# Small stages between single gathers: the schedule of a hybrid diffusion block on one core

## The chip, the core and the metric

The kernel runs on one core of a Trainium2 chip. The metric is the device time of one execution in microseconds (us). Engines that work here: PE (TensorE, matmuls), VectorE (DVE), ScalarE (ACT), GpSimd (POOL, which issues the gathers), SyncE (SP, which issues all other loads), and the 16 DMA engines.

## The reference

Two layers with a residual norm around each part, over 256 context tokens and 256 latent tokens of width 1024, all in float32. Only the latent stream is returned.

```python
# layer 0: convolution || attention (8 query heads, 2 key heads of 64), then PEER
# layer 1: bidirectional mLSTM (4 heads), then PEER.  Post-norm: x = LN(ALPHA * x + gate * y)
def block(xb):                        # PEER, 128 tokens at a time
    qh = (xb @ w_q).reshape(128, 8, 2, 128)
    s1 = jnp.einsum('thd,hkd->thk', qh[:, :, 0], sub_k1)
    s2 = jnp.einsum('thd,hkd->thk', qh[:, :, 1], sub_k2)
    v1, i1 = lax.top_k(s1, 16)
    v2, i2 = lax.top_k(s2, 16)
    sc, pos = lax.top_k(v1[..., :, None] + v2[..., None, :] as 256 candidates, 16)
    eid = take(i1[..., :, None] * 128 + i2[..., None, :], pos)
    g = jax.nn.softmax(sc, axis=-1)
    act = jax.nn.gelu(jnp.einsum('thed,td->the', u_tab[eid], xb))
    return jnp.einsum('the,thed->td', g * act, v_tab[eid])
```

Each token picks 8 heads x 16 = 128 of 16384 experts, and an expert is a row of 2 x 1024 floats (u and v). A tile of 128 tokens therefore needs 128 gathers of 128 rows of 8 KB, 1 MB each. Layer 0 does four tiles (context 0 and 1, latent 2 and 3), layer 1 the two latent tiles: 768 gathers.

## The kernel before

**A slot.** The gathers run through a ring of eight buffers (`RING`). GpSimd waits until PE has freed the buffer, and issues the next gather (line 624). When it has landed, VectorE multiplies the u half with the token's row and sums it (line 1364), ScalarE makes gelu of it (line 960), times the gate (963), times the identity matrix (968), and PE multiplies that diagonal matrix with the v half into a PSUM sum `expert_sum` (line 777), which frees the buffer. A group is eight slots, and 16 groups make a tile (`GPT`). VectorE copies the indices of a group 16 slots ahead (line 1351).

**Stages.** All else is cut into stages: `ln1`, `ln2` (norm, modulation and transposing of two tiles), `gate`, `val`, `q`, `kv`, `merge`, `mk`, `mv` and so on (a weight unit of 1 MB each, PE's line 648), `rope`, `sc` and `av` (scores and values of an attention head group), eight `conv` pieces of 8 taps for two of four channel blocks (line 1232), `chan` (norm of the convolution's output), `post` (the residual norm of two tiles, lines 1097 to 1108), eight router parts `r` (a unit of w_q, the keys' scores, and VectorE's top 16 of two score sets, lines 1268 to 1276), `picka` and `pickb` (the final top 16 and the expert numbers of four of eight heads, lines 1295 to 1345), `mod` and `msum` (the conditioning vectors of the next layer), and `close` (the residual norm of a tile behind its 128 slots).

**The order.** `order()` writes one list of stages and of runs of groups, `("experts", q, k)`. `spread(stages, groups)` shares the groups among the stages by `COST`; `first_experts` puts one group ahead of each router part and pick. Each engine walks this list in order and does its own share of each stage; nothing else decides who comes first on an engine. SP walks the plain list. For ScalarE and VectorE `sooner` (line 176) puts one group of slots ahead of the stages in which they only empty PE's banks (on VectorE the router too), so that they work on a group while PE does the stage; and it pulls `rope` (VectorE) and its square root `rroot` (ScalarE) ahead of the `mod` and `msum` that stand in front of them, and `head3` on VectorE ahead of the `mo` units. PE does a stage and then the groups behind it. Between the stages of the start (before the first slot) and of the middle (between slot 511 and slot 512, where the mLSTM runs) stand no slots.

**Waits.** PE's results go through six PSUM banks; a weight unit can be loaded when PE has finished the one three before it (`NW`). PE may start a tile's slots when VectorE has read the former sum (`sum_taken`). GpSimd's first gather of a layer waits for the first half pick.

Of the kernel before, what the change touches and what calls it, by code (L numbers as in the profile page):

```python
# [19 lines left out]
ALU = mybir.AluOpType  # L20
ACT = mybir.ActivationFunctionType
AX = mybir.AxisListType
# [21 lines left out]
HALF = PH // 2  # L44
# [20 lines left out]
CONV_PIECES = 8  # L65


def kind(name):

    return name if name in ("ln1", "ln2") else name.rstrip("0123456789")  # L70
# [11 lines left out]
def order():  # L82
# [3 lines left out]

    def mixer0(s):

        ready = [("ln1", 0, s)] + parts("gate", 2, 0, s) + parts("val", 2, 0, s)
        qs, conv = parts("q", 2, 0, s) + [("kv", 0, s)], parts("conv", CONV_PIECES, 0, s)  # L90
        sc, av = parts("sc", 4, 0, s), parts("av", 4, 0, s)
        if s == 1:
            heads = [st for pair in zip(sc, av) for st in pair]
            o = ready + [qs[0], conv[0], qs[1], conv[1], qs[2], ("rroot", 0, s), ("rope", 0, s)]
            for c in range(4):
                o += heads[2 * c:2 * c + 2] + [conv[2 + c]]
            o += conv[6:]
        else:

            mods = [mod_pairs(0, ks) for ks in ((4, 5), (6, 7), (8,), (9, 10), (11,))]  # L100
            o = ready + [st for pair in zip(conv[:3], qs) for st in pair] + [conv[3]] + mods[0] + [("rroot", 0, s), ("rope", 0, s)]
            o += [sc[0], av[0], sc[1], av[1], sc[2], av[2], sc[3], av[3]]
            for c in range(4):
                o += mods[1 + c] + [conv[4 + c]]
            o += [("msum", 0, MODS - 1)]
        o += [("chan", 0, s)] + parts("merge", 4, 0, s) + [("post", 0, s), ("ln2", 0, s)]
        return o + parts("r", 8, 0, s)[:4]

    def picks(t):
        return [(f"pick{x}{half}", t // 4, t) for half in range(2) for x in "ab"]  # L110

    walk = mod_pairs(0, (0, 1)) + [("norm", 0, 0)] + mod_pairs(0, (2, 3)) + [("msum", 0, 3)] + mixer0(0) + picks(0)[:2] + [("begin", 0, 0)]
    q = 0

    def experts(k):
        nonlocal q
        walk.append(("experts", q, k))
        q += k

    def spread(stages, groups):  # L120

        total, done, went = sum(COST[kind(st[0])] for st in stages), 0, 0
        for st in stages:
            walk.append(st)
            went += COST[kind(st[0])]
            k = round(went / total * groups) - done
            if k > 0:
                experts(k)
                done += k

    def first_experts(l, s, t):

        for st in parts("r", 8, l, s)[4:] + picks(t)[2:] + picks(t + 1):
# [1472 lines left out]
```

## Time and profile before

| | us |
|---|---|
| median of 3 runs (2904.62 to 2911.44) | 2909.51 |
| the profiled execution | 2907.38 |
| its span | 2905.5 |

| engine | busy | share of the span |
|---|---|---|
| PE | 2219.6 | 76% |
| VectorE | 1660.5 | 57% |
| POOL | 990.6 | 34% |
| ScalarE | 901.8 | 31% |
| gathers (software queue) | 805.36 MB | 66.9% of 16 engines |
| all other loads (hardware queue) | 150.61 MB | 13.6% of 16 engines |

The first gather is issued at 337 us, slot 511 ends at 1915, slot 512 is issued at 2218 and slot 767 ends at 2894. A busy share is an average over stretches with and without gathers; what a stage costs is to be read from the stretch in which it stands. A wait is shown with what ended it.

### The profile page before, as it was taken

How to read it: one execution, taken by the hardware profiler on the slowest of the kernel's cores; microseconds unless marked ns; L12 is line 12 of the kernel's file. 1: busy time of each engine (PE TensorE's matmuls, PEld its weight loads, DVE VectorE, ACT ScalarE, POOL GpSimd, SP SyncE). 2: the span in 40 equal slices, each digit the busy share in tenths (PEclk: the TensorE clock that was granted, in tenths of full speed). 3: DMA queues.
4: the chain of work that ended last, by engine and by line, in shares of the span. 5: the costliest groups of instructions: out<-in, count | busy, mean ns of one | idle time of the engine just before them, and what ended most of it. 6: DMA issues, size and time to landing. Idle time of an engine off the chain costs nothing. (4 is left out here: it accounts for less than half of the span.)

```text
span 2905.5 us, 26029 instructions
## 1 busy us (share of the span) xinstructions
PE 2219.6 (76%) x6928; PEld 1164.7 (40%) x6928; DVE 1660.5 (57%) x4003; ACT 901.8 (31%) x2699; POOL 990.6 (34%) x772
## 2 busy tenths in 40 slices
PE   5856595897878686967876869978765957878886
PEld 3525352463435352533322325546653522222222
DVE  1653658756874676686444444444446695555555
ACT  1120133433543333323333333322201333333333
POOL 0000232343443234433443434400002335656664
PEclk7867797998999898988998989979887989999999
DMA  6343597998889998979999989942235979999997
GB/s 235 143 178 133 192 427 321 360 398 360 350 334 375 361 398 358 391 325 389 427 426 394 427 358 427 423 185 89 100 123 225 408 304 390 427 402 428 428 428 332
DMA packets 137169, 957.32 MB, mean 329 GB/s; under 512 B 17096, under 2 KB 17608, under 8 KB 23248
## 3 DMA queue, kind: packets, MB, share of 16 engines
q0 software_dynamic: 110592, 805.36, 66.9%
q1 hardware_dynamic: 26464, 150.61, 13.6%
q8 instruction: 52, 0.85, 0.1%
q14 instruction: 61, 0.50, 0.0%
HBM read 954.76 MB, written 1.15 MB: 329 GB/s over the span
## 5 line engine op out<-in xcount | busy, mean ns | idle before, releaser
L777 PE MATMUL expert_sum<-ring,diag 128*128 128x512 f32 x3072 | 1474.1, 626 | 438.9 <-ACT diag L968 437.1
L624 POOL DMA_INDIRECT ring<-in_uv,rows_idx x768 | 990.4, 1290 | 1886.0 <-issue 755.7
L1364 DVE CUSTOM_DVE_ANT_0 ring<-ring,h 128x1024 f32<-128x1024 f32 x768 | 924.5, 1224 | 768.0 <-DMA ring<-in_uv,rows_idx 763.8
L777 PEld LDWEIGHTS expert_sum<-ring,diag 128*128 128x128 f32 x3072 | 577.3, 197 | 1307.5 <-ACT diag L968 657.0
L960 ACT ACTIVATE gel<-dots 128x1 f32<-128x1 f32 x768 | 153.7, 200 | 1045.5 <-DVE dots L1364 1045.2
L968 ACT ACTIVATE diag<-con,wexp 128x128 f32<-128x128 f32 x768 | 308.2, 401 | 25.8
L648 PE MATMUL bank<-ht,w 128*128 128x256 f32 x1216 | 276.8, 388 | 4.5 <-ACT ht L869 3.2
L648 PEld LDWEIGHTS bank<-ht,w 128*128 128x128 f32 x1216 | 236.2, 195 | 47.1 <-issue 14.9
L963 ACT ACTIVATE wexp<-gel,gates 128x1 f32<-128x1 f32 x768 | 226.2, 294 | 40.3
L648 PE MATMUL bank<-w,ht 128*128 128x256 f32 x960 | 212.2, 382 | 2.5 <-ACT ht L937 1.5
L648 PEld LDWEIGHTS bank<-w,ht 128*128 128x128 f32 x960 | 183.9, 192 | 33.7 <-issue 8.9
L869 ACT ACTIVATE arena<-bank 128x256 f32<-128x256 f32 (+1 forms) x92 | 43.4, 484 | 279.5 <-PE bank L648 221.4
L656 PE MATMUL bank<-con,h 128*128 128x128 f32 x128 | 25.8, 383 | 109.4 <-DVE h L1137 91.3
L675 PE MATMUL bank<-w,cvec 128*32 128x256 f32 x768 | 67.1, 449 | 40.4 <-DMA w<-in_w_mod 40.4
L874 ACT ACTIVATE std<-std 128x4 f32<-128x4 f32 (+2 forms) x21 | 4.3, 207 | 214.6 <-DVE std L1077 168.4
L656 PEld LDWEIGHTS bank<-con,h 128*128 128x128 f32 x128 | 23.0, 204 | 115.8 <-DVE h L1137 95.4
L1364 DVE DVE_READ_ACCUMULATOR2_ANT dots<- 128x1 f32 x768 | 62.9, 82 | 0.0
L656 PE MATMUL bank<-con,arena 128*128 128x128 f32 x140 | 26.7, 356 | 43.2 <-DVE arena L1218 24.6
L675 PEld LDWEIGHTS bank<-w,cvec 128*32 128x32 f32 x768 | 27.0, 122 | 77.5 <-DMA w<-in_w_mod 36.5
L1251 DVE TENSOR_TENSOR h<-bank,rows 128x256 f32<-128x256 f32 x24 | 10.0, 424 | 81.9 <-PE bank L648 81.9
L1268 DVE MAX8 arena<-bank 128x8 f32<-128x128 f32 x96 | 23.8, 290 | 53.3 <-PE bank L768 50.1
L869 ACT ACTIVATE ht<-bank 128x512 f32<-128x512 f32 (+1 forms) x40 | 21.6, 554 | 95.8 <-PE bank L656 74.9
(152 smaller groups left out, 1223.1 us busy)
## 6 DMA issues: line engine op xcount, KB each, us to landing
w<-in_w_mod SPq DMA_DIRECT2D x48, 1024.0 KB, 8.8
w<-in_w_q SPq DMA_DIRECT2D x24, 1024.0 KB, 5.3
w<-in_ml_w_in SPq DMA_DIRECT2D x18, 1024.0 KB, 5.1
w<-in_ab_w_in SPq DMA_DIRECT2D x14, 1024.0 KB, 7.2
ring<-in_uv,rows_idx POOLq DMA_INDIRECT x768, 13.6
w<-in_ab_w_out SPq DMA_DIRECT2D x8, 1024.0 KB, 8.8
rows<-mod_d SPq DMA_DIRECT2D x14, 512.0 KB, 7.4
w<-in_ml_w_out SPq DMA_DIRECT2D x4, 1024.0 KB, 4.9
```

The source lines that it names most:

```text
L624: pool.indirect_dma_start(out=ring[:, j % RING, :], out_offset=None, in_=a[f"uv{l}"][:, :], in_offset=bass.IndirectOffsetOnAxis(ap=rows_id ...
L648: mm = pe.matmul(out, l, r, start=(i == 0), stop=(i == len(pairs) - 1))
L656: mm = pe.transpose(out, src, con[0:k, C_ID:C_ID + k])
L675: mm = pe.matmul(bank(n)[j:j + 32, half * UW:(half + 1) * UW], cvec[:, k, :], wu[:, k, :], start=(k < 4), stop=(k >= 4), skip_group_check= ...
L777: mm = pe.matmul(expert_sum[:, c * 512:(c + 1) * 512], diag[:, j % NDIAG, :], ring[:, j, D + c * 512:D + (c + 1) * 512], start=(first and ...
L869: drains(act.activation(dst, src, ACT.Copy), n)
L960: act.activation(gel[:, b:b + GROUP], dots[:, b:b + GROUP], ACT.Gelu).then_inc(gelu_ready, 1)
L963: act.activation(wexp[:, b + k:b + k + 1], gel[:, b + k:b + k + 1], ACT.Copy, scale=gates[:, bass.ds(column + j + k, 1)]).then_inc(wexp_re ...
L968: act.activation(diag[:, (j + k) % NDIAG, :], ident, ACT.Copy, scale=wexp[:, b + k:b + k + 1]).then_inc(diag_ready, 1)
L1251: drains(dve.tensor_tensor(h[:, NS * s + i, lo:lo + UW], bank(n)[:, 0:UW], rows[:, 0, lo:lo + UW], ALU.add), n)
L1268: chains(dve.max(v[:, 0:8], src))
L1364: dve.tensor_tensor_reduce(out=r, in0=r, in1=h[:, t, :], scale=1.0, scalar=0.0, op0=ALU.mult, op1=ALU.add, accum_out=dots[:, b:b + 1]).the ...
```

## The change

- Work is cut finer. Sixteen conv pieces of 4 taps; picks by quarters (two heads) instead of halves; a router part is `r` (with the first top 16) and `rx` (the second, VectorE alone); norms go tile by tile and in two stages each, the statistics (`xs`, `ys`, `posts`, `closes`) and the rest (`xn`, `yn`, `postn`, `closen`); `rope` likewise (`ropes`, `rope`), and `chan` becomes `chanc`, `chans`, `chan`. Square roots have columns of their own.
- Stages stand between single slots, `("slots", n, k)`, and `spread` shares slots by `WEIGHT`. `first_gathers` gives 84 slots to the second half of the router and the picks of two tiles (before some 64); the mixer of the latent tokens gets 150 slots.
- `sooner` goes. `lay_out` gives each engine its own list: `STEPS` says in which order the engines do a stage and how many slots later than the one before (`PD3`: PE at the stage's place, VectorE three slots on). Where there are no slots (start and middle) the gaps are nil and the written order holds on each engine; only `head3` keeps its earlier place on VectorE, `rope` doesn't.
- The first gather of a layer waits for two quarter picks.

```diff
-    def first_experts(l, s, t):
-
-        for st in parts("r", 8, l, s)[4:] + picks(t)[2:] + picks(t + 1):
-            if st[0][:5] != "pickb":
-                experts(1)
-            walk.append(st)
+    def first_gathers(l, s, t):
+
+        gathers(4)
+        spread(router(l, s)[8:] + picks(t)[4:], 40)
+        spread(picks(t + 1), 40)
+
+    first_gathers(0, 0, 0)
+    spread(mixer0(1) + picks(2)[:4], 2 * E - 84 - 22)
+    gathers(22)
+    first_gathers(0, 1, 2)
+    spread([...mod and msum of layer 1...] + norm("x", 1, 0)
+           + parts("mk", 2, 1, 0) + parts("mv", 4, 1, 0) + [("mg", 1, 0)], 2 * E - 84 - 12)
+    gathers(12)
...
+WEIGHT = {"xs": 1.5, "xn": 3.3, "gate": 5.5, "val": 6, "q": 6, "kv": 6, "ropes": 2, "rope": 4, "sc": 5, "av": 7, "conv": 3.2, "chanc": 1,
+          "chans": 2, "chan": 3, "merge": 6, "posts": 3.9, "postn": 3.3, "ys": 1.5, "yn": 3.3, "r": 7, "rx": 3, "picka": 3.8, "pickb": 5,
+          "mod": 3, "msum": 1, "mk": 6, "mv": 6, "mg": 5}
+STEPS = {
+    "norm": "DA", "xs": "DA1", "xn": "DP2A1", "ys": "DA1", "yn": "DP2A1", "posts": "DA1", "postn": "D", "closes": "D2A1", "closen": "D1",
+    "ropes": "DA1", "rope": "DP2A1", "gate": "PA3", "val": "PD3", "q": "PD3", "kv": "PD3", "merge": "PD3", "mod": "PA1", "msum": "PD1",
+    "sc": "PD2A", "av": "DP2A", "conv": "D", "chanc": "PA1", "chans": "DA1", "chan": "DP2A1", "r": "PA2D2", "rx": "D", "picka": "DA1", "pickb": "D",
...
+def lay_out(walk):
...
+        steps = STEPS.get(kind(st[0]), "")
+        serial = at in (0, 4 * E, 6 * E) and kind(st[0]) not in ("closes", "closen")
+        stop = next(b for b in (0, 4 * E, 6 * E) if at <= b)
+        place = max([at] + [end[n] for n in needs(st) if n in end])
+        i = 0
+        while i < len(steps):
+            e, gap = steps[i], 0
+            if i + 1 < len(steps) and steps[i + 1].isdigit():
+                gap = int(steps[i + 1])
+                i += 1
+            i += 1
+            place = min(stop, max(place + (0 if serial else gap), last[e]))
+            last[e] = place
+            out[e].append((place, st))
+        end[st] = place
...
-                    pool.wait_ge(eid_ready, 2 * p + 1)
+                    pool.wait_ge(eid_ready, 4 * p + 2)
...
+            def add_to_x(t, s, y, key):
+                do(dve.tensor_tensor(h[:, t, :], y, gmod[:, s, :], ALU.mult))
+                if key == "close":
+                    dve.sem_inc(sum_taken, 1)
+                do(dve.scalar_tensor_tensor(out=x[:, t, :], in0=x[:, t, :], scalar=ALPHA, in1=h[:, t, :], op0=ALU.mult, op1=ALU.add))
+                spread_of(key, x[:, t, :])
+
+            def norm_x(t, key):
+                apply(key, x[:, t, :], x[:, t, :])
+                do(dve.tensor_tensor(x[:, t, :], x[:, t, :], lngb[:, 0, :], ALU.mult))
+                dve.tensor_tensor(x[:, t, :], x[:, t, :], lngb[:, 1, :], ALU.add).then_inc(post_done, 1)
```

## Rows read from the trace of the kernel before

**Rows 1.** Windows: start:end, length, busy us (instructions) per engine, clock, DMA share, GB/s.

```profile
337.00:546.00 209.00, 156.48 (x425) 80.46 (x425) 152.06 (x446) 68.59 (x212) 80.88 (x71) 0.87 0.89 364
546.00:1131.00 585.00, 488.03 (x1461) 267.26 (x1461) 382.65 (x856) 227.53 (x667) 213.27 (x185) 0.92 0.90 366
1131.00:1320.00 189.00, 144.01 (x399) 75.11 (x398) 134.22 (x388) 65.19 (x206) 70.57 (x59) 0.89 0.88 364
1320.00:1915.00 595.00, 479.54 (x1467) 211.78 (x1465) 287.33 (x522) 198.27 (x631) 245.97 (x198) 0.93 0.97 408
2218.00:2420.00 202.00, 155.03 (x419) 80.43 (x420) 144.96 (x436) 68.34 (x215) 82.80 (x71) 0.88 0.88 356
2420.00:2895.00 475.00, 378.80 (x767) 130.89 (x765) 244.40 (x413) 174.92 (x575) 296.86 (x185) 0.99 0.99 417
```

**Rows 2.** The chain of waits: start us, us, what; an undisturbed stretch, PE's slots.

```profile
2476.75 2.00 PE expert_sum L777 x4
...
2513.54 2.00 PE expert_sum L777 x4
```

**Rows 3.** The chain of waits, router parts between groups of slots.

```profile
2254.33 14.00 PE expert_sum L777 x32
2268.33 6.92 PE bank L648 x32
2276.62 8.87 PE expert_sum L777 x20
```

**Rows 4.** Waits from 546 to 1131: who <- for whom: us, times, longest.

```profile
POOL ring L624 <- PE expert_sum L777: 267.6, 32, 28.4
DVE ring L1364 <- DMA ring<-in_uv,rows_idx: 143.9, 83, 6.0
```

**Rows 5.** The chain of waits, first dot of three groups between half picks.

```profile
2349.43 1.22 DVE ring L1364
...
2374.91 1.22 DVE ring L1364
...
2400.18 1.23 DVE ring L1364
```

**Rows 6.** Timeline, the half pick ahead of the first gather: first and last instruction.

```profile
319.89 0.42 DVE L1295 TENSOR_TENSOR arena<-arena 128x256 f32<-128x256 f32 x1
...
335.63 0.22 DVE L1345 TENSOR_TENSOR gates<-arena,small 128x64 f32<-128x64 f32 x1
```

**Rows 7.** Groups of instructions by line: shapes, count, busy us, mean ns, idle before.

```profile
L952 ACT ACT_TABLE_LOAD x12 | 15.4, 1283 | 0.2
L1295 DVE TENSOR_TENSOR arena<-arena 128x256 f32<-128x256 f32 x12 | 5.1, 425 | 0.8
L1329 DVE TENSOR_TENSOR arena<-arena 128x64 f32<-128x64 f32 x12 | 2.7, 225 | 0.4
```

**Rows 8.** The windows again, PE's slots alone: busy PE, PEld.

```profile
546.00:1131.00 585.00, 337.22 (x738) 143.17 (x739) 0.92 0.90 366
```

**Rows 9.** Timeline of post and norm of two tiles, and of one close.

```profile
250.53 2.36 DVE L1097 TENSOR_TENSOR h<-h,gmod 128x1024 f32<-128x1024 f32 x2 [0.64 <-DVE h L1251]
...
274.10 2.36 DVE L1137 TENSOR_TENSOR h<-h,rows 128x1024 f32<-128x1024 f32 x2
...
1915.04 1.22 DVE L1097 TENSOR_TENSOR h<-expert_sum,gmod 128x1024 f32<-128x1024 f32 x1 [3.04 <-PE expert_sum L777]
...
1922.36 1.23 DVE L1108 TENSOR_TENSOR x<-x,lngb 128x1024 f32<-128x1024 f32 x1
```

**Rows 10.** Timeline of PE: the last slot of the second tile.

```profile
1148.27 1.98 PE L777 MATMUL expert_sum<-ring,diag 128*128 128x512 f32 x4 [0.46 <-ACT diag L968]
```

**Rows 11.** Timeline of rope ahead of the first gather: its first operation, the msum, its end.

```profile
113.02 0.83 DVE L1179 TENSOR_TENSOR arena<-arena 128x640 f32<-128x640 f32 x1
...
117.41 1.87 PE L648 MATMUL bank<-ring,con 128*2 128x512 f32 x2 [1.27 <-ACT ring L869]
...
119.79 0.82 DVE L1186 TENSOR_TENSOR arena<-arena 128x640 f32<-128x640 f32 x1
...
120.67 1.01 PE L656 MATMUL bank<-con,arena 128*128 128x128 f32 x6 [0.35 <-DVE arena L1186]
```

More of the change, by code:

```diff
@@ L43 @@
 E = PH * TOPK
-HALF = PH // 2
+QH = PH // 4
 NB = 6
@@ L103, in mixer0 @@
+            o += [st for pair in heads for st in pair]
             for c in range(4):
-                o += mods[1 + c] + [conv[4 + c]]
+                o += mods[1 + c] + pieces[4 + c]
             o += [("msum", 0, MODS - 1)]
-        o += [("chan", 0, s)] + parts("merge", 4, 0, s) + [("post", 0, s), ("ln2", 0, s)]
-        return o + parts("r", 8, 0, s)[:4]
+        return o + [("chanc", 0, s), ("chans", 0, s), ("chan", 0, s)] + parts("merge", 4, 0, s) + norm("post", 0, s) + norm("y", 0, s) + router(0, s)[:8]
@@ L109, in picks @@
     def picks(t):
[L110 to L122, printed above, removed]
+        return [(f"pick{x}{k}", t // 4, t) for k in range(4) for x in "ab"]
@@ new lines, in order, with gathers, spread @@
+    walk = mod_pairs(0, (0, 1)) + [("norm", 0, 0)] + mod_pairs(0, (2, 3)) + [("msum", 0, 3)] + mixer0(0) + picks(0)[:4] + [("begin", 0, 0)]
+    at = 0
+    def gathers(n):
+        nonlocal at
+        while n:
+            k = min(n, E - at % E)
+            walk.append(("slots", at, k))
+            at, n = at + k, n - k
+            if at % E == 0:
+                walk.extend([("closes", at // E - 1, 0), ("closen", at // E - 1, 0)])
+    def spread(stages, n):
+        total, went, done = sum(WEIGHT[kind(st[0])] for st in stages), 0, 0
@@ L149, in order @@
         "score3", "head2", "mo0", "mo1", "mo2", "mo3", "og", "head3")]
-    walk += [("heads", 1, 1)] + parts("merge", 4, 1, 1) + [("post", 1, 1), ("ln2", 1, 1)] + parts("r", 8, 1, 1)[:4]
-    walk += picks(4)[:2] + [("begin", 1, 0)]
-    first_experts(1, 1, 4)
-    experts(2 * GPT - 7)
-    out = []
+    walk += [("heads", 1, 1)] + parts("merge", 4, 1, 1) + norm("post", 1, 1) + norm("y", 1, 1) + router(1, 1)[:8]
+    walk += picks(4)[:4] + [("begin", 1, 0)]
+    first_gathers(1, 1, 4)
+    gathers(2 * E - 84)
@@ L157, in order @@
+def lay_out(walk):
+    at, last, end = 0, {e: 0 for e in "PAD"}, {}
+    out = {e: [] for e in "PAD"}
     for st in walk:
[L158 to L159 removed]
+        if st[0] == "slots":
+            at += st[2]
             continue
[L161 to L167 removed]
@@ L1381, in close @@
+                    for j in range(n % RING, n % RING + k):
+                        slot(q, q % 2, t, j)
+                        if j == RING - 1 and q + 2 not in (4 * GPT, 4 * GPT + 1, 6 * GPT, 6 * GPT + 1):
+                            stage_rows(column + 2 * RING, q % 2)
             def close(st):
```

616 lines of the change are left out of this document (330 added, 286 removed), and 3 rows, old and new, of tables (STEPS, k).

## The prediction

> **What bounds the kernel now.** I read the windows first. From 337 to 1915 us (512 gathers, layer 0) and from 2218 to 2895 us (256 gathers, layer 1) the DMA share is 0.88 to 0.99, while PE is at 75 to 83% and VectorE at 48 to 73% [rows 1]. So the gathers' traffic is the resource, and what can be won is its idle time: some 58 us in the stretch 546 to 1131 (0.90 of 585), 23 or 24 us in each of the three stretches with routers and picks (0.89, 0.88, 0.88), 18 us in the mod units' stretch (0.97 of 595), 5 in the last [rows 1]. Outside these two phases (0 to 337, 1915 to 2218) no gather runs: whatever is added there is paid in full.
>
> Then the pace. In an undisturbed stretch PE takes a slot at 2476.75 and the 15th after it at 2513.54: 2.45 us a slot, which is the gathers' pace (1 MB each) [rows 2]. With a backlog PE takes eight slots in 14.00 us, 1.75 each [rows 3]. So after a stall of T us the machine wins back only 0.7 us a slot.
>
> Then who holds the gathers. In 546 to 1131 GpSimd waited 267.6 us for PE to free a slot, while VectorE waited 143.9 us for landings [rows 4]: both at once means that the ring of eight runs dry and full in turns. The chain shows two patterns. Router: eight slots 14.00, then a unit of 6.92 us and the keys, next slots at 2276.62: 22.3 us for eight slots and a part [rows 3]; traffic alone needs 8 x 2.45 + 2.45 = 22.1, so this is even. Half a pick: VectorE starts its eights at 2349.43, 2374.91, 2400.18, every 25.4 us [rows 5], where traffic needs 19.6. Here VectorE binds and each half costs 6 us.
>
> **The change, part by part.** All sums are for the profiled run, 2907.4 us (span 2905.5 plus 1.9); the median of the runs, 2909.5, is 2 above it.
>
> *1. The three starts (84 slots each, before 64 with the same routers and picks).* Four slots, 10 us. Router parts and two quarter picks share 40 slots by weight (40 + 17.6 = 57.6, 0.69 slot a unit): a part (weight 10) gets 6.9 slots, PE 6.9 x 1.75 + 8.3 (2268.33 to 2276.62 [rows 3]) = 20.4, four of them 82. A quarter pick on VectorE: half a pick lasts from 319.89 to 335.85, 16.0 us [rows 6]; a tensor op of 64 elements is 225 ns and of 256 is 425 ns [rows 7], so 158 ns of each are fixed, and some 14 such small ops with their gaps are paid twice: 16.0/2 + 2.2 = 10.2 us. Two of them over 12.2 slots, with dots at 1.14: 34 us, VectorE-bound by 2 us each. Four quarters over 40 slots: 10.2 + 11.4 = 21.6 of 24.5, covered by traffic, 98 us. Sum 224, with first landing 230. If the small ops cost nothing extra this is 4 less; at 0.3 us each, 4 more.
>
> The Trainium skill (VectorE: DVE Perf Modes, "The TRN2 errata") says that small tiles pay the fixed cost each time, with (N+151)/0.96 ns for fp32; by it 64 elements would be 224, and the trace agrees with 225 [rows 7].
>
> *2. The second half of layer 0's mixer (150 slots for it, before about 176).* PE's stage work there is 488.0 - 337.2 = 151 us [rows 1, 8]. PE alone: 151 + 150 x 1.75 = 414. Traffic alone: 150 slots and 15 weight units at 2.45, and 5.5 MB of rows and keys (13 us at that pace) = 417. But each stage has its own bound, and weights of 273.4 over 150 slots give 0.55 slot a unit: eleven units 3.3 slots, 12.7 us on PE = 140; four router parts 5.5 slots, 17.9 on PE = 72; 16 conv pieces on VectorE, 3.2 + 2.0 = 83; rope two tiles 22; post-norms 8.6 a tile (1915.04 to 1923.6 [rows 9]) with slots 26; the four other norms 36; two quarter picks 31; four heads 100; the channel norm 12. Sum 522 if no stage lent time to the next, 417 if all did. The ring of eight lends some 8 us; pieces of 3 us fit, so I take the middle, 475. Then 22 plain slots, 54.
>
> First half of layer 0: 230 + 475 + 54 = 759. Before: 337 to 1150.3 [rows 1, 10] = 813. **-54**, bounds -7 (522) and -112.
>
> *3. The rest of layer 0 (12 mod units, norms, mk, mv, mg over 160 slots).* 98.6 weight, 1.6 slot a unit. Traffic 160 x 2.45 + 30 x 2.45 + 3 = 469, nothing else reaches it. 224 + 469 + 12 x 2.45 + last slots 5 = 727, plus 12 for the closes and bursts that still show. Before 1150 to 1915 = 765. **-26** (bounds 0 and -46).
>
> *4. Layer 1.* 6 + 224 + 172 x 2.45 + 5 = 656, before 2218 to 2894 = 676. **-20** (0 and -28). Close in two steps, two slots late: PE's wait for the sum grows by 2 us, VectorE's burst halves; even.
>
> *5. The serial phases pay.* (a) Rope of the first half was pulled ahead of the msum that PE delivers at 119.2; VectorE did it from 113.02 to 120.61 and PE's last turn came at 120.67 [rows 11]. Now it stands behind that msum and goes tile by tile: 120.0 + 2 x 4.2 = 128.4: **+8**. All four heads hang on it. (b) Post and norm: 250.53 to 276.46 for two tiles chained, 25.9 us [rows 9]; tile by tile 2 x (8.6 + 5.9) = 29.0, less 1 as PE turns the first tile early: **+2** here, +2 in layer 1, +1 at 1924. (c) Two quarter picks instead of half a pick ahead of the first gather: 20.4 - 16.0 = **+4.4**, twice. Sum **+22**, bounds +14 and +30.
>
> *6. ScalarE's tables.* A load is 1.28 us [rows 7], an exp between gelus costs two. Twelve picks become 24; by my count 15 more switches, 38 us on an engine at 39% in the busiest stretch [rows 1]. Free where diags are ahead of PE, in full on the slot's path otherwise: 0 to 38, I take **+5**, nearer to nothing as most stand in VectorE-led bursts.
>
> The Trainium skill (ScalarE: Activation LUTs, "Table sets: the hidden batching unit") speaks against this: functions of one set should be batched, and a switch costs 2.66 us with its drain. By it 30 loads would be 80 us of ScalarE's time, 42 more than by the row; no row shows the drain as a gap.
>
> SP's loads keep their order; its waits for a free unit hang on PE's place, which moves by a few slots only: nothing. More unrolled code: nothing, no row shows a fetch as a wait. PE's granted clock is 0.87 to 0.93 where stages stand between gathers and 0.99 in the last stretch [rows 1]: it drops to the lower of its two levels after PE has stood idle, so fewer pauses can give some back; I take nothing.
>
> Sum: -54 - 26 - 20 + 22 + 5 = **-73**: 2834 for this execution, 2836 beside the median.
>
> **Rivals.**
> *A. The bounds stay local.* Ring and pieces lend almost nothing: part 2 at 510 (-19), parts 3 and 4 win half (-13, -10). For: PE in the mixer is at 83% and VectorE at 65%, both would have to go above 90%. Against: today's pattern is a burst of 16 us, twice what the ring holds. -42 + 27 = -15: **2894**; with 522, another 12 more.
> *B. Slower: VectorE waits for PE.* Until now VectorE did eight dots between PE's stage and its own step; now three, and with a backlog it gets there in 3.4 us, while PE needs 6.9 for the unit. It stands with landed rows in the ring, and has less lead when its next burst comes. There are about 45 such steps in the gather phases (17 units, 12 mods, 12 router parts, 4 heads). From 73/45 = 1.6 us lost at each, the gain is gone; at 2.2 us: +99 - 73 = +26, **2935**. For: 2.3 us is all the distance between dot and PE when traffic binds. Against: after its stage PE has three diags ready, 5.2 us of work.
> *C. Better:* the mixer at 430 (-45), the others at their bounds (-15): **2776**; needs PE above 93% of the time.
> *D. No change:* pieces mend the local stalls but the freed traffic only meets a later stage, slot 512 ends at the same time; gains 27, pays 27. **2909.** Against: idle traffic is 100 us in layer 0, and there is no other chain to the last slot.
>
> **Chances.** Forecast 0.52 (2805 to 2875), A 0.17, B 0.16, C 0.10, D 0.05. Over 0.2% (5.8 us, about what this kernel's runs can tell) faster: 0.52 + 0.10 + 0.14 of A = 0.76; within: D and 0.03 of A, 0.08; slower: B, 0.16. Range 2772 to 2912, from C to the far end of A: it leaves out B.
>
> **What would show it.** First gather at 351, not 337 (step 5); rope's turns some 8 us behind the msum. Routers: slots at 20 us for seven. Picks: no VectorE stretch over 11 us without a dot. DMA share in the mixer 0.95 or more, and slot 256 some 40 us earlier than 1150, after the 14 paid. GpSimd's wait for PE stays, as PE frees slots, but without pauses of over 20 us. Table loads ahead of the picks' exp: near 22 in place of 12 [rows 7]. Wrong if VectorE's steps behind PE show waits of 2 us and more for the banks (B), or if PE stands idle ahead of diags in the mixer for as long as now (A, D).

## The result

| | us |
|---|---|
| kernel before, median of 7 runs (2901.49 to 2913.04) | 2908.48 |
| changed kernel, median of 7 runs (2886.85 to 2897.5) | 2888.82 |
| changed / before | 0.9945, 95% interval 0.993 to 0.996 |
| profiled execution after; its span | 2889.99; 2888.1 |

The change makes the kernel 20 us (0.55%) faster, and the interval is clear of 1. The forecast was 73 us faster, 2836. The measured time lies in its range, some 5 us from rival A's 2894.

The windows of the changed kernel, cut within 2 us of its own marks: first gather issued at 347.6, PE done with 84 slots at 585.0, with 234 at 1130.3 and with 256 (tiles 0 and 1) at 1179.3; slot 511 ends at 1907.8, slot 512 is issued at 2221.3, slot 767 ends at 2876.7. Columns as in [rows 1]: start:end, length, busy us (instructions) of PE, PEld, VectorE, ScalarE, POOL, then PE's clock, DMA share, GB/s.

```profile
348.00:587.00 239.00, 195.92 (x500) 96.42 (x500) 183.60 (x557) 97.36 (x284) 109.64 (x92) 0.91 1.00 412
587.00:1132.00 545.00, 442.94 (x1331) 240.12 (x1332) 351.78 (x827) 216.31 (x588) 178.97 (x151) 0.93 0.87 330
1132.00:1320.00 188.00, 158.75 (x437) 78.93 (x435) 134.02 (x398) 72.32 (x218) 91.27 (x70) 0.99 1.00 410
1320.00:1908.00 588.00, 487.21 (x1480) 209.60 (x1480) 310.47 (x608) 213.14 (x663) 253.07 (x201) 0.95 1.00 418
2221.00:2420.00 199.00, 164.92 (x436) 83.61 (x437) 152.78 (x482) 79.79 (x239) 90.62 (x76) 0.92 0.97 397
2420.00:2878.00 458.00, 368.83 (x749) 130.03 (x747) 245.69 (x440) 172.32 (x560) 281.61 (x180) 0.99 0.99 417
```

Against [rows 1]: the stretches with routers and picks had DMA shares of 0.89, 0.88 and 0.88 and have 1.00, 1.00 and 0.97; the mod units' stretch went from 0.97 to 1.00. Only the mixer (second row) did not follow: 0.87. The profiled execution is 17 us faster where 73 were forecast. The stretch from the first gather to slot 256, which holds the mixer, came out 73 us worse than forecast, and the rest gave some 16 back.

The waits of VectorE and GpSimd in the mixer, 587 to 1132 (who <- for whom: us, times, longest):

```profile
DVE small L1297 <- PE bank L723: 34.8, 4, 9.4
DVE h L1347 <- PE bank L723: 31.1, 8, 5.5
DVE arena L1235 <- PE bank L723: 28.7, 4, 17.5
DVE rstd L1143 <- ACT std L952: 26.7, 9, 6.4
DVE arena L1370 <- PE bank L846: 23.0, 4, 10.8
DVE arena L1245 <- PE bank L723: 15.9, 4, 5.3
DVE ring L1465 <- DMA ring<-in_uv,rows_idx: 10.8, 5, 3.3
...
POOL ring L699 <- PE expert_sum L854: 306.5, 68, 10.2
```

The kernel before, 546 to 1131, VectorE's longest waits for a bank and for the root:

```profile
DVE h L1251 <- PE bank L648: 23.3, 4, 10.1
...
DVE rstd L1066 <- ACT std L874: 1.4, 5, 0.3
```

Before, VectorE's dots waited 143.9 us for landings [rows 4]; now they wait 10.8. In their place VectorE stands 134 us at PE's banks (34.8 + 31.1 + 28.7 + 23.0 + 15.9, and 7.6 at a smaller group: 141; before, 44 with two smaller groups) and 26.7 us for ScalarE's root (line 952; before 1.4). In a wait for a landing VectorE has no rows to work on; in a wait for a bank it stands although rows may lie in the ring. GpSimd's wait for PE did not go (267.6 in 585 us before, 306.5 in 545 now), but its longest fell from 28.4 to 10.2 us.

Windows of 20 us inside the mixer show the second half of the story:

```profile
627.00:647.00 20.00, 20.00 (x69) 12.91 (x68) 5.55 (x10) 6.75 (x22) 7.33 (x7) 1.00 0.94 338
647.00:667.00 20.00, 20.00 (x74) 13.87 (x73) 8.11 (x19) 2.70 (x9) 3.55 (x4) 1.00 0.98 365
...
867.00:887.00 20.00, 15.21 (x56) 7.97 (x57) 19.60 (x47) 9.86 (x32) 7.12 (x6) 1.00 0.83 314
...
1107.00:1127.00 20.00, 12.90 (x25) 5.28 (x26) 19.24 (x58) 9.76 (x27) 5.85 (x6) 0.91 0.88 343
```

In the first two (units) PE is busy 20.00 of 20 and VectorE 5.55 and 8.11; in the last two (a head beside pieces of the convolution; a router part's top 16 and a quarter pick) VectorE is busy 19.60 and 19.24 and PE 15.21 and 12.90. The engine that binds changes, and neither mean (PE 81%, VectorE 65%) shows it.

### The profile page after: what moved, and what is told of

It reads as the page before. It is cut to its first block, busy times and chain, and to the rows that moved or that the text cites. A ratio compares the mean times of both kernels' runs of the same rounds, so it can differ in the third digit from the quotient of the medians.

```text
span 2888.1 us, 26622 instructions
## 1 busy us (share of the span) xinstructions
PE 2243.1 (78%) x6928; PEld 1161.7 (40%) x6928; DVE 1704.3 (59%) x4313; ACT 952.0 (33%) x2754; POOL 1005.7 (35%) x772
## 4 chain that ended last, share of the span: by engine, by line
PE 24%; DMA 16%; DVE 14%; issue 5%; POOL 5%; ACT 3%; POOLq 0%; DVEq 0%; ACTq 0%; SPq 0%
DMA ring<-in_uv,rows_idx 16%; PE expert_sum L854 12%; PE bank L723 11%; POOL ring L699 5%; DVE ring L1465 4%; ACT diag L1041 1%; DVE stats L1150 1%; DVE arena L1436 1%; PE bank L731 1%; DVE arena L1439 1%; DVE arena L1441 1%; ACT wexp L1038 1%; ACT L952 0%; DMA rows<-mod_d 0%; ACT gel L1036 0%
## 5 line engine op out<-in xcount | busy, mean ns | idle before, releaser
L854 PE MATMUL expert_sum<-ring,diag 128*128 128x512 f32 x3072 | 1498.2, 632 | 441.5 <-ACT diag L1041 425.5
L699 POOL DMA_INDIRECT ring<-in_uv,rows_idx x768 | 1005.5, 1309 | 1853.8 <-PE expert_sum L854 801.1
L1347 DVE TENSOR_TENSOR h<-bank,rows 128x256 f32<-128x256 f32 x24 | 10.2, 425 | 90.0 <-PE bank L723 90.0
L1297 DVE TENSOR_REDUCE small<-bank 128x1 f32<-128x256 f32 (+1 forms) x32 | 17.9, 558 | 59.1 <-PE bank L723 59.1
L947 ACT ACTIVATE ring<-bank 128x512 f32<-128x512 f32 (+1 forms) x21 | 12.3, 595 | 117.6 <-PE bank L750 102.2
```

Source lines behind the costliest of these rows:

```text
L699: pool.indirect_dma_start(out=ring[:, j % RING, :], out_offset=None, in_=a[f"uv{l}"][:, :], in_offset=bass.IndirectOffsetOnAxis(ap=rows_id ...
L854: mm = pe.matmul(expert_sum[:, c * 512:(c + 1) * 512], diag[:, j % NDIAG, :], ring[:, j, D + c * 512:D + (c + 1) * 512], start=(first and ...
L947: drains(act.activation(dst, src, ACT.Copy), n)
```

## Experiments

Eighteen kernels ran; fifteen stand in the table, the three that leave work out further down. "Mixer" is the time from the end of PE's 84th slot to its 234th (545 us in the changed kernel, 524 and so on in the others), read from each kernel's trace, or from the 58th where the first start has 58 slots. The median of the kernel before was between 2907.2 and 2910.9 in these sessions. Differences in the text are of medians; by the ratios they are up to 6 us larger or smaller, and where two intervals overlap a difference is not shown.

The expectations name theories by letters. B: VectorE's waits at PE's banks cost time. L: each stage of the mixer has its own bound. R: the wait for ScalarE's root is a loss of its own. S: the added table loads took the gain. P: it is the single slots that keep the ring of eight moving.

| kernel | median us | ratio to before (95%) | mixer |
|---|---|---|---|
| changed kernel | 2888.8 | 0.9945 (0.993 to 0.996) | 545 |
| rope early at the start | 2888.6 | 0.9924 (0.9906 to 0.9942) | 549 |
| VectorE six slots behind PE | 2875.3 | 0.988 (0.986 to 0.99) | 524 |
| 58 slots in the first start | 2883.8 | 0.9917 (0.99 to 0.9934) | 581 for 176 |
| picks without exp (gates not a softmax) | 2897.7 | 0.9957 (0.9942 to 0.9972) | 548 |
| eights in the mixer | 2912.3 | 1.0019 (1.0009 to 1.0029) | 567 |
| eights in the starts | 2910.3 | 1.0005 (0.9993 to 1.0017) | 546 |
| eights in both | 2930.6 | 1.0084 (1.0069 to 1.01) | 566 |
| root one slot later | 2874.5 | 0.9887 (0.9867 to 0.9907) | 531 |
| six slots, 58 in the start | 2879.1 | 0.99 (0.9883 to 0.9917) | 573 for 176 |
| and the root one slot later | 2863.1 | 0.983 (0.9811 to 0.9849) | 560 for 176 |
| the same with 80 in the start | 2866.7 | 0.9853 (0.9832 to 0.9873) | 512; 521 for its 154 |
| with 84, other weights | 2870.9 | 0.986 (0.984 to 0.988) | 522 |
| eight slots and not six | 2885.5 | 0.9914 (0.9898 to 0.9931) | 568 for 176 |
| six, 58, root, rope early | 2858.2 | 0.9821 (0.9798 to 0.9844) | 557 for 176 |
| five and not six | 2851.2 | 0.9803 (0.979 to 0.9817) | 551 for 176 |

### The distance behind PE

The edit sets VectorE's step of the units, of the scores and of the router parts further behind PE's:

```diff
-    "gate": "PA3", "val": "PD3", "q": "PD3", "kv": "PD3", "merge": "PD3", ... "sc": "PD2A", ... "r": "PA2D2", ... "mv": "PD3"
+    "gate": "PA3", "val": "PD6", "q": "PD6", "kv": "PD6", "merge": "PD6", ... "sc": "PD5A", ... "r": "PA2D5", ... "mv": "PD6"
```

> The changed kernel with longer gaps between PE's stage and VectorE's (or ScalarE's) step behind it: six slots in place of three for val, q, kv, merge and mv, five in place of two for the scores and the router's top 16. In the mixer of the latent tokens VectorE waits 141 us for PE's banks. Theory B (these waits take VectorE's lead and so cost time): the waits fall to under 50 us and the mixer, 545 us from slot 84 to slot 234, gets 20 to 40 us shorter. Theory L (the mixer is bound stage by stage, by PE in the units and by VectorE in the norms, and VectorE waits only where PE is the bound): the waits fall too, the time stays within 8 us of the changed kernel.

It ran at 2875.3, some 14 us below the changed kernel, and the mixer is 21 us shorter, at the lower end of theory B's 20 to 40. Its mixer, 595 to 1119, window and waits:

```profile
595.00:1119.00 524.00, 439.15 (x1332) 242.19 (x1332) 355.13 (x827) 215.19 (x590) 173.94 (x151) 0.93 0.89 345
```

```profile
DVE ring L1465 <- DMA ring<-in_uv,rows_idx: 100.6, 48, 7.2
DVE rstd L1143 <- ACT std L952: 30.5, 9, 8.1
DVE h L1347 <- PE bank L723: 8.4, 4, 3.6
DVE small L1297 <- PE bank L723: 7.4, 4, 3.5
```

The bank waits shrank from 141 us to some 21, and VectorE's wait for landings came back, from 10.8 to 100.6 us. So 120 us of waits were exchanged, and only 21 us of time came of it (545 to 524). A wait that another replaces is worth little: most of the bank waits covered time that VectorE spends waiting for rows when they are gone.

Further out it turns. With 58 slots in the start and the root one slot later, eight slots against six:

> The kernel that ran at 2863 with VectorE's steps eight slots behind PE's and not six. Theory B is a matter of distance: VectorE's bank waits in the mixer were 141 us at three slots and some 12 at six. If what is left of them still counts: 1 to 3 us less. If they are as good as gone, a longer distance only delays what hangs on the step (the next matmuls of a head, a unit's turn): the same within 2 us, or up to 8 more.

2885.5 against 2863.1: 22 us slower. VectorE's bank waits are then gone from the list of its waits in the mixer; there are landings (104.7 us between 640 and 1119) and the root, yet the starts, the mixer and layer 1 all got longer (first 58 slots 198 us against 188, the 176 of the mixer 568 against 560, layer 1 662 against 657). That the next stage has to wait for what VectorE does later is the likely reason; which stage it is was not isolated. Five slots, on the best kernel:

> The kernel that ran at 2858 (six slots behind PE, root one later, 58 slots in the start, rope early) with VectorE's steps five slots behind PE's. Three slots cost some 15 to 20 us against six, eight cost 22. If the cost on the short side comes from VectorE standing at banks, five slots (4 dots' time at PE's 1.75 us a slot is 7.0, a unit is 6.9) are just enough: 2855 to 2861. If the bank waits come back: 2862 to 2870.

2851.2, the lowest median of all kernels that do all the work, and under the 2855 to 2861 expected. The interval overlaps that of the same kernel at six slots (2858.2), so five over six is not shown by the times alone. Its mixer, 541 to 1092, with its window and its longest bank waits:

```profile
541.00:1092.00 551.00, 476.98 (x1436) 255.55 (x1435) 384.88 (x881) 237.12 (x664) 204.37 (x177) 0.97 0.94 374
```

```profile
DVE h L1355 <- PE bank L731: 15.6, 6, 4.2
DVE arena L1243 <- PE bank L731: 11.4, 3, 6.6
DVE small L1305 <- PE bank L731: 8.7, 3, 3.2
```

The bank waits are 41 us where the same kernel at six slots has 12, the waits for landings 86.5 where it has 118.6, and the mixer is 6 us shorter (551 and 557). That would put the best place where the waits begin and not where they are gone; shown are only that six slots beat three and that six beat eight.

### The root's place

```diff
-    "xs": "DA1", "xn": "DP2A1", "ys": "DA1", "yn": "DP2A1", "posts": "DA1", "postn": "D", "closes": "D2A1", "closen": "D1",
-    "ropes": "DA1", "rope": "DP2A1", ... "chan": "DP2A1"
+    "xs": "DA1", "xn": "D1P2A1", "ys": "DA1", "yn": "D1P2A1", "posts": "DA1", "postn": "D1", "closes": "D2A1", "closen": "D2",
+    "ropes": "DA1", "rope": "D1P2A1", ... "chan": "D1P2A1"
```

Timeline of the changed kernel in a post-norm, VectorE and then ScalarE (start us, us, engine, line, operation, idle before it and what ended it):

```profile
969.98 0.15 DVE L1155 TENSOR_SCALAR std<-mv 128x1 f32<-128x1 f32 x1
970.05 1.22 DVE L1465 CUSTOM_DVE_ANT_0 ring<-ring,h 128x1024 f32<-128x1024 f32 x1
...
971.19 1.22 DVE L1465 CUSTOM_DVE_ANT_0 ring<-ring,h 128x1024 f32<-128x1024 f32 x1
...
973.82 0.17 DVE L1143 RECIPROCAL rstd<-std 128x1 f32<-128x1 f32 x1 [1.40 <-ACT std L952]
...
971.31 0.20 ACT L1036 ACTIVATE gel<-dots 128x1 f32<-128x1 f32 x1 [13.81 <-DVE dots L1465]
...
971.87 0.40 ACT L1041 ACTIVATE diag<-con,wexp 128x128 f32<-128x128 f32 x1
972.29 1.28 ACT L952 ACT_TABLE_LOAD   x1
973.58 0.20 ACT L952 ACTIVATE std<-std 128x1 f32<-128x1 f32 x1
```

The variance is out at 970.13, and ScalarE stands idle then (13.81 us up to 971.31). But its list has one slot ahead of the root, and that slot's gelu needs a dot that ends at 971.3; so the root's table load starts at 972.29, and VectorE, behind two dots, waits 1.40 us for the root. Nine such waits are 26.7 us in the mixer.

> The changed kernel with one edit: VectorE's second steps of the norms, of rope and of the channel norm stand one slot later (and the one that closes a token tile one more), so that ScalarE's root has a dot's time to come. On top of the two other edits it gave 16 us. Theory R (a loss of its own): 10 to 16 us less than the changed kernel's 2889, and VectorE's wait for the root falls from 26.7 us in the mixer to under 15. Rival I (interplay: with the bank waits in place VectorE is late anyway and the ring stands full): 0 to 5 us less.

2874.5, 14 us less than the changed kernel: theory R, alone and without the other edits. The root's wait fell to 16.3 us, not quite to the under 15 expected, and the mixer to 531. On top of the two other edits it gave 16 (2879.1 to 2863.1):

> The run before, and VectorE's second steps of the norms, rope's turn and the channel norm one slot later, so that ScalarE's root has a dot's time to come. In the changed kernel VectorE waits 26.7 us for that root in the mixer (9 times, 6.4 at most) and stands in a burst then. Theory R: these waits are part of the local bounds, 6 us of PE's idle time fall in them: 2 to 8 us less than the run before it. Rival: what VectorE does one slot later PE's next stage gets one slot later, or the wait only turns into one for a landing: no change within 3 us, or 3 us more.

That is more than the 2 to 8 expected: the root's waits fell only from 28.6 to 18.3 us over the 176 slots of the mixer, and the mixer by 13 (573 to 560). A pause also costs what comes behind it on PE, as the last section shows; how much of the 13 that is was not isolated.

### The slots' shares

> The changed kernel with the slots of layer 0's first half shared otherwise: 58 slots for the first start (30 and 24 in place of 40 and 40) and 176 for the mixer (as many as before the change) in place of 150. Theory L (the mixer lasts about as long with more slots in it, as they go into the idle time of the stages): the mixer grows by 15 to 25 us for its 26 slots, the start shrinks by 40 to 45, and the whole is 15 to 30 us faster. Theory B or a bound of PE (each slot costs its 1.75 to 2.0 us of PE): the mixer grows by 45 to 55 and nothing is won.

```diff
-    def first_gathers(l, s, t):
+    def first_gathers(l, s, t, m=40, k=40):
...
-    first_gathers(0, 0, 0)
-    spread(mixer0(1) + picks(2)[:4], 2 * E - 84 - 22)
+    first_gathers(0, 0, 0, 30, 24)
+    spread(mixer0(1) + picks(2)[:4], 2 * E - 58 - 22)
```

2883.8, 5 us less than the changed kernel, with intervals that overlap. The start shrank by 48 us and the mixer grew by 36 (581 and 545), between theory L's 15 to 25 and the 45 to 55 of a bound of PE. Together with the six slots it gave nothing:

> Both edits that helped so far, together: VectorE's steps stand six slots behind PE's and not three, and the first start has 58 slots, so that the mixer has 176 (as before the change). Apart they gave 14 and 5 us against the changed kernel's 2889. If they mend different losses (B: the bank waits, L: too few slots beside the mixer's stages) they add: 2867 to 2873. If both mend the same pause of the ring: 2872 to 2878. With 176 slots and no bank waits, should the mixer's time from the 58th to the 234th slot be above 570 us, then local bounds hold it, and neither was the cause of most of the miss.

2879.1 against 2875.3 for the six slots alone, with intervals that overlap: the two did not add. That fits the reading that both mend the same pause, but as the 5 us were not clear of the noise, it does not show it. The 176 slots took 573 us, above the 570 set beforehand as the sign that local bounds hold the rest. With the root's edit as well, 80 slots in the start in place of 58:

> Six slots behind PE, the root one slot later, and 80 slots in the first start (154 for the mixer, 58 and 176 in the run at 2863). The question is whether the mixer needs the slots that the change took out of it. Theory L (each stage has its own bound, and a slot beside it costs the mixer 1.14 to 1.75 us, where plain ones cost 2.45): 22 slots shifted to a start with traffic-bound stretches win nothing or lose 5 us: 2863 to 2869. If slots in the start cover its picks as well as they would cover the mixer: 2863 within 2 us. If the start wins more from them: 2855 to 2861.

2866.7 against 2863.1, again overlapping: where the slots stand hardly matters. And shares among the mixer's stages:

```diff
-"sc": 5, "av": 7, ... "posts": 3.9, "postn": 3.3
+"sc": 8, "av": 10, ... "posts": 5.5, "postn": 4.5
```

> Six slots behind PE and the root one slot later, 84 slots in the start, and the mixer's 150 slots in other shares: weights 8 and 10 and not 5 and 7 for the heads' two stages, 5.5 and 4.5 and not 3.9 and 3.3 for the post-norm's, so the units', routers' and conv pieces' fall by a tenth. Theory L says that a slot taken from a stretch where PE is full wins 1.75 us and one put in a stretch that VectorE leads costs 1.14, or nothing where the ring has landed rows: some 12 slots move, 5 to 9 us less than with 80 or 84 slots and the old shares. If the heads are PE's own stretches (PE 15 to 17 of 20 us there), nothing within 3 us.

2870.9, and a mixer of 522 us for its 150 slots (521 for the 154 of the run with 80 in the start; 512 there between the 84th and the 234th): the 5 to 9 us did not come. This was a prediction of theory L on where slots are cheap, and it missed. A likely reason is that more slots beside the heads, where VectorE was at 19.6 of 20 us in the changed kernel, cost their whole dots there; it was not isolated.

### Is it one bound or many?

With the waits mended, 560 us for 176 slots remain, and traffic alone would ask about 480 (176 slots, 15 units and 5.5 MB at 2.45 us). Two runs take work away, each on one engine, and a third takes both; on the kernel that ran at 2863. What they leave out changes the mixer's output, and so also which experts are gathered behind it.

```diff
 for c in (2 * (piece // 8), 2 * (piece // 8) + 1):
+    if s == 1 and k % 4:
+        continue
```

> On the kernel that ran at 2863 (six slots behind PE, the root one later, 58 slots in the start): in the mixer's second half VectorE does only 8 of the 31 taps of each channel of the convolution (its output is not the reference's there). That takes about 38 us from VectorE's 340, all of it in 16 stretches that VectorE leads. The mixer's 176 slots take 560 us now, traffic alone asks about 480. Theory L (each stretch has its own bound): a piece with two slots falls from 5.3 us to its traffic's 4.6, and VectorE arrives earlier at the heads' steps between: 8 to 25 us less. If VectorE's sum bounds the mixer: 35 to 40 less. If PE or the traffic does: within 4 us of 2863.

```diff
-[... for k in range(KD)]
+[... for k in range(KD // 2 if J["gate0", 0, 1] <= n < J["r4", 0, 1] else KD)]
```

> The same kernel, and PE takes only half of the terms of each product of the 256-wide units (gate, value, q, kv, merge, first router parts) in the mixer's second half, so their outputs are not the reference's; VectorE's and ScalarE's work and all loads stay. Some 15 units lose about 3.4 us each on PE, 51 us of its 404. Theory L: a unit with 3.9 slots takes 6.9 + 6.8 = 13.7 us on PE where its traffic asks 12.0, so 1.7 each: 20 to 30 us less, and nothing in the heads, conv pieces and norms. If PE's sum bounds: 45 to 50 less. If VectorE's or one common traffic bound does: within 5 us of 2863.

> Both parts of the work left out together (three quarters of the convolution's taps on VectorE, half of the units' terms on PE, second half of the mixer only). Theory L: the two gains add within 5 us, as they come from different stretches, and the mixer stays some 20 us or more above 480 for the heads and norms. One common bound: the sum is much less than, or much more than, what the two won apart (VectorE's work hidden behind PE's comes out only when both go).

| | median | gain | mixer, 176 slots |
|---|---|---|---|
| all work | 2863.1 | | 560 |
| conv's taps, 38 us of VectorE | 2846.8 | 16 | 547 |
| units' terms, 42 us of PE | 2834.5 | 29 | 539 |
| both | 2823.6 | 40 | 525 |

Windows of the four, in the same order (each over its own 58th to 234th slot; one kernel a fence):

```profile
541.00:1101.00 560.00, 482.88 (x1434) 258.29 (x1435) 388.36 (x883) 238.62 (x668) 203.90 (x177) 0.95 0.93 368
```

```profile
540.00:1087.00 547.00, 471.08 (x1434) 254.11 (x1435) 351.16 (x789) 236.88 (x663) 208.00 (x176) 0.98 0.95 376
```

```profile
542.00:1081.00 539.00, 441.15 (x1196) 215.88 (x1196) 386.39 (x882) 238.44 (x666) 202.38 (x177) 0.93 0.95 383
```

```profile
544.00:1069.00 525.00, 432.31 (x1195) 211.92 (x1196) 351.18 (x790) 238.25 (x666) 208.02 (x177) 0.95 0.97 393
```

Neither engine is the bound: each cut wins part of itself, and the two gains add (16 + 29 = 45 in the medians, 40 measured; 12 + 23 = 35 by the ratios, 35 measured; 13 + 21 = 34 in the mixer, 35 measured). That is theory L, and it rules out that VectorE alone or PE alone sets the mixer's time. The DMA share climbs from 0.93 to 0.97 only when both are lightened.

The traffic's 480 is too low a mark, though. A share of 0.93 of 560 us is 521 us in which the DMA engines were busy, and 0.97 of 525 is 509; they moved 368 and 393 GB/s there, against 417 at a share of 0.99 in the changed kernel's last stretch. So with both lightened only some 16 us of DMA time are idle, and most of the 45 us above 480 is traffic that runs slower beside the other work. Why it does was not isolated.

### What the single slots are worth

```diff
-            k = round(went / total * n) - done
+            k = min(n, round(went / total * n / unit) * unit) - done      # unit = 8 in the named stretch, 1 elsewhere
```

> The changed kernel with one edit: in the second half of layer 0's mixer (150 slots) the slots between the stages are handed out in eights, as before the change, the same stages in the same order and the same number of slots in all; the starts and the second half of layer 0 stay in single slots. Theory L (the mixer's time is the sum of what its stages need one by one, and the place of the slots lends little): the mixer still takes 540 to 550 us from the 84th to the 234th slot, the kernel 2885 to 2895. Rival P (the single slots do keep the ring of eight moving, and it is only the waits of VectorE behind PE that hid the gain): eights cost 15 us or more in the mixer, 2904 or more. Rival B (VectorE waits for PE's banks at three slots' distance): eights give VectorE a whole group of dots where a stage's step used to fall after three, so its bank waits fall from 141 us and the kernel comes out at 2870 to 2880.

> The changed kernel with one edit: in the three starts (84 slots each with the second router and two and more picks) the slots are handed out in eights. What the starts gained by single slots is tested: the 84 slots take 239 us now, where traffic alone asks 206. If the single slots gave it, a burst of a quarter pick and more falls together and each start costs 8 to 20 us more: 2913 to 2950 in all. If the shares alone gave it (the same work over 84 slots and not 64), the kernel stays at 2885 to 2895.

> The changed kernel with the slots handed out in eights in the starts and in the mixer, all else of the change kept. Apart, the two edits cost 21 and 23 us. If the single slots gave these two gains and they are separate: 2928 to 2938, which is above the kernel before by what the change pays elsewhere (serial phases, fewer slots beside the mixer). If the two share a gain: 2912 to 2922. Above 2940: bursts of both kinds meet in the ring.

Eights in the mixer cost 23 us, in the starts 21 (just under what was expected), in both 42 (2912.3, 2910.3, 2930.6 against 2888.8). The mixer in eights, 584 to 1151, has a DMA share of 0.82 and PE's clock falls to 0.90:

```profile
584.00:1151.00 567.00, 450.43 (x1333) 245.98 (x1332) 354.15 (x827) 212.69 (x585) 171.32 (x151) 0.90 0.82 318
```

So rival P was right, and the first form of L, that the slots' place in the mixer lends nothing, fell: the single slots earned 23 us in the mixer as well. L holds only for what is left when they are there. With both put back, the rest of the change (finer stages, lists of their own, and single slots only in the second half of layer 0 and the end of layer 1) is 23 us slower than the kernel before.

### ScalarE's tables

> The changed kernel with the exp of the picks replaced by a copy (this leaves the softmax's exp out, so the gates have other values; the expert numbers and all waits stay). It takes away 44 of 103 table loads of ScalarE, 56 us of its time. Theory S (the 32 loads that the change adds are where the expected gain went): 15 us or more faster than the changed kernel, most of it in the stretches with picks. Theory L: these stand where VectorE is the bound, 0 to 6 us faster.

```diff
-                act.activation(sc[:, hs, :], sc[:, hs, :], ACT.Exp).then_inc(scexp_ready, 1)
+                act.activation(sc[:, hs, :], sc[:, hs, :], ACT.Copy).then_inc(scexp_ready, 1)
```

The picks' gates are not a softmax there. Table loads by line in the changed kernel, and then without exp:

```profile
L1036 ACT ACT_TABLE_LOAD x44 | 56.5, 1283 | 0.8
L952 ACT ACT_TABLE_LOAD x22 | 28.2, 1283 | 0.4
L1029 ACT ACT_TABLE_LOAD x22 | 28.2, 1283 | 0.4
```

```profile
L1036 ACT ACT_TABLE_LOAD x24 | 30.8, 1283 | 0.4
L952 ACT ACT_TABLE_LOAD x22 | 28.2, 1283 | 0.4
```

42 loads, 54 us of ScalarE's time, are gone, and the kernel is not faster (2897.7, ratio 0.9957 against 0.9945, intervals that overlap). Theory S is out. The picks' loads are hidden; it is the root, at line 952, that VectorE waits for.

### The serial start

> The changed kernel with one thing put back: ahead of the first gather, rope (VectorE) and its square roots (ScalarE) stand again ahead of the two mod units and their msum. The trace of the changed kernel shows PE's last rope turn at 125.8 us against 120.7 before. If this place costs what the trace shows, the first gather comes 5 us earlier (343 in place of 348) and the whole is 5 us faster than the changed kernel, so 0.9945 becomes about 0.993 of the kernel before. If the time is hidden by the loads of the mod units behind it (rival), nothing changes.

```diff
+    for e, names in (("D", ("ropes", "rope")), ("A", ("ropes",))):
+        w = walks[e]
+        early = [st for st in w if st[0] in names and st[2] < 2]
+        for st in early:
+            w.remove(st)
+        at = w.index(("msum", 0, 4) if e == "D" else ("mod", 0, 4))
+        w[at:at] = early
```

VectorE in the changed kernel and then with rope early: rope's first operation, its last, and the heads' first reduction.

```profile
117.48 0.80 DVE L1262 TENSOR_TENSOR arena<-arena 128x640 f32<-128x640 f32 x1
...
124.87 0.82 DVE L1275 TENSOR_TENSOR arena<-arena 128x640 f32<-128x640 f32 x1
129.32 0.42 DVE L1297 TENSOR_REDUCE small<-bank 128x1 f32<-128x256 f32 x1 [3.63 <-PE bank L723]
```

```profile
115.24 0.83 DVE L1270 TENSOR_TENSOR arena<-arena 128x640 f32<-128x640 f32 x1
...
122.66 0.82 DVE L1283 TENSOR_TENSOR arena<-arena 128x640 f32<-128x640 f32 x1
127.54 0.42 DVE L1305 TENSOR_REDUCE small<-bank 128x1 f32<-128x256 f32 x1 [2.83 <-PE bank L731]
```

The heads start 1.8 us earlier, although the convolution ahead of them ended 2 us later in that execution (115.15 against 113.1): rope's place is worth 3 to 4 us of the chain. The first gather came 1 us earlier (346.5 against 347.6) and not 5. In the median rope's place did not show here (2888.6 and 2888.8; the ratios differ by 6 us, with intervals that overlap), and on the kernel of 2863 it may:

> The kernel that ran at 2863 with rope of the first half put back ahead of the sum that PE delivers, as before the change. On the changed kernel this moved the median by 0.3 us, but in its profile the heads began 2 us nearer to the convolution's end than without it, and the first gather came 1 us earlier. If the serial start is simply as long as its chain: 2858 to 2861. If it is hidden (other work of the start then ends the chain): 2862 to 2866.

2858.2 against 2863.1, with intervals that overlap. The starts of single executions differ by more than that: the first gather was issued between 346.3 and 351.6 us in kernels whose edits touch nothing ahead of it but rope.

## Why the prediction missed

**1. The starts (forecast 224 us for 84 slots, 230 with the first landing): right in mechanism, some 5 us short each.** They took 237 (347.6 to 585.0), 229 and 235 us, the first at a DMA share of 1.00, and its own bounds were 4 us to either side. The run in eights there made them 6, 9 and 5 us longer, so the single slots are part of what filled them.

**2. The mixer (forecast 475, bounds 417 and 522): the step that failed.** It took 545, above its own upper bound, and the first half of layer 0 lasted 831.7 us where the forecast said 759 and the kernel before took 813 ([rows 1, 10]). The forecast worked out each stage's own maximum, 522, and then took the middle to 417, arguing that a ring of eight and pieces of 3 us would lend time from stage to stage. By its own estimate the ring lends some 8 us; it took off 47, and no row stood behind that. The working at 522 was nearly right: with VectorE's waits mended by six slots the mixer takes 524, with the root's edit as well 521 for 154 slots (512 for 150 of them). Two waits that the sum put at nothing had set it at 545: VectorE standing at PE's banks three slots behind (21 us of mixer), and ScalarE's root (14). The lower bound was too low as well: the DMA engines were busy 0.87 of the 545 us, 474, with the traffic that it priced at 417. The step also took PE's slots at 1.75 us throughout; here the 150 slots have 298.5 us of PE (601 matmuls in the mixer), 1.99 each. Of the signs that the prediction named, slot 256 came 29 us later than before and not 40 earlier, the DMA share is 0.87 and not 0.95, and waits for a bank of 2 us and more are there, up to 17.5; the pauses of GpSimd of over 20 us did go.

**3 and 4. The rest of layer 0, and layer 1 (forecast -26 and -20): right, the first a little short.** The end of the 256th slot to that of the 512th went from 764.7 us to 728.5, -36 and inside its bounds; 10 of it lie in the first slot behind the close of tile 1, which now ends 5.1 us after the last slot of tile 1 and before 14.8. The first issue of layer 1 to its last slot went from 675.7 to 655.4, -20. Rival A's "half of parts 3 and 4" did not come.

**5. The serial phases (forecast +22): right in sum, its terms less so.** The start is 10.5 us longer (first gather 337.2 to 347.6, of which single executions differ by some 5), the middle 10.2 (303.3 to 313.5). Rope was to cost 8; VectorE ends it 5 us later than before (125.69 against 120.61, [rows 11]), because the msum in front of it was taken at 116.87 and not at 120. The run with eights in both places agrees with it: without the gains of the single slots there the kernel is 23 us slower than before.

**6. The tables (forecast +5): right in their number, wrong in where they cost.** There are 103 loads after and 71 before, 32 more where 30 were forecast. The picks' loads were named as the risk and cost nothing. The root's wait was not in the sum at all: the norms now go tile by tile, with a root each (22 loads at line 952, where the roots of the kernel before had 17), and behind it VectorE waits. Putting VectorE's second step one slot later won 14 us of it back.

The Trainium skill (ScalarE: Activation LUTs, "What ACT_TABLE_LOAD costs") puts a switch at 2.66 us with its drain. The timeline above shows no such gap: the diag ends at 972.27, the load starts at 972.29, takes 1.28, and the root follows at 973.58. By the page's price the 42 loads taken out would have been an estimated 112 us of ScalarE's time, by the rows 54; either way no time came of it.

**The rivals.** A said 2894 and was nearest (2888.8). It had the mixer's mechanism, but its number is in part luck: its mixer of 510 was 35 us too short, and its half of parts 3 and 4 33 us too long. B's mechanism is there, at a small part of its price: the edit that moved most of its 45 steps won 14 us, 0.3 to 0.4 for each, where it needed 1.6 to eat the forecast's gain. Its argument that PE has three diags ready and so hides the wait held only in part. A and B were not exclusive: the measured 545 is A's local bounds plus B's waits plus the root's, which no rival named. The chances treated them as cases, where they were terms of one sum, and 0.52 for the middle of two bounds rested on no row.

## What to carry to other kernels

Where stages with different limits follow each other in fixed lists, start from the sum of each stage's own bound, and take less only for lending that a trace shows. When a dependent step gets a place of its own behind another engine's, the distance is a thing to tune: three slots and eight were both worse here than six, and at five some waits were back without a loss; the same holds for a small step on a third engine that both ends wait for, such as a root. Before counting a wait as lost time, ask what it would turn into: 120 us of bank waits taken away were 100 us of waits for landings.

## What the runs showed of the hardware

In this kernel a pause of PE costs more than its length. PE in the changed kernel's post-norm, first the timeline, then the windows of the same stretches:

```profile
964.50 5.31 PE L854 MATMUL expert_sum<-ring,diag 128*128 128x512 f32 x12
972.32 3.09 PE L854 MATMUL expert_sum<-ring,diag 128*128 128x512 f32 x4 [2.51 <-ACT diag L1041]
...
986.31 3.42 PE L854 MATMUL expert_sum<-ring,diag 128*128 128x512 f32 x4 [2.85 <-ACT diag L1041]
```

```profile
964.50:969.80 5.30, 5.30 (x13) 2.09 (x11) 4.33 (x6) 0.00 (x0) 2.21 (x2) 1.00 0.68 234
972.30:975.40 3.10, 3.08 (x4) 0.82 (x4) 1.63 (x5) 3.03 (x5) 0.00 (x0) 0.62 1.01 420
986.30:989.70 3.40, 3.39 (x4) 0.97 (x4) 1.93 (x5) 3.30 (x6) 0.00 (x0) 0.56 0.94 325
```

At a granted clock of 1.00 three slots take 5.31 us, 1.77 each. After 2.51 and 2.85 us without work a slot takes 3.09 and 3.42, at a granted clock of 0.62 and 0.56, so mostly at the lower level (1.2 GHz, 0.5). The 28 slots of the changed kernel that follow a pause of 3 us or more took 3.41 us on average, some 430 slots without one 1.93. That is a part of why the mixer's slots cost 1.99 us, and a VectorE-led stretch costs PE time too: with three quarters of the convolution's taps left out on VectorE, the same 1434 matmuls of PE took 471.1 us in place of 482.9, at a clock of 0.98 and not 0.95.
